# An encoder block on eight cores: the input RMSNorm moves from a stage of its own into the first channel pass of the conv projection

## The chip, the cores and the metric

The kernel runs on the 8 cores of one Trainium2 chip, the same program on each; a core computes one of the eight sequences of the batch (4096 positions, 1024 channels). Cores exchange nothing. The time of a run is that of its slowest core, in device microseconds (us). A core has five engines that work through queues of their own, in order, and wait for each other by semaphores: TensorE (PE: matmuls and transposes), VectorE (DVE), ScalarE (ACT), GpSimd (POOL) and SyncE (SP, which only issues DMAs here). POOL issues DMAs too.

## The reference, cut to what the change touches

```python
u = rms_norm(h, norm_mix_g[l])          # h is x; y = x * rsqrt(mean(x*x) + 1e-6) * g
proj = u @ w_in[l]
conv_a, conv_gate, q, k, v, gate_logits = jnp.split(proj, split_idx, axis=-1)
z = conv_a * jax.nn.sigmoid(conv_gate)
z = depthwise_conv(z, conv_dw_w[l], conv_dw_b[l])     # 31 taps along the sequence, per channel
z = jax.nn.silu(layer_norm(z, conv_ln_g[l], conv_ln_b[l]))
conv_out = z @ w_conv_out[l]
...
# windowed attention on q, k, v; gated sum of both branches; h = h + merged @ w_out
# h = h + ConvFFN(rms_norm(h)); output rms_norm(h)
```

## The kernel before

The program is a row of stages, each a block with a barrier at its end: the input norm, the conv pass, LayerNorm with the conv output projection and v, attention with q and k, the merge with the second norm, the FFN up-projection with its conv, and the down-projection with the last norm. Every stage writes its operations into the queues by a small scheduler (`Sched`): it keeps for each buffer who wrote and read it last, adds the semaphore waits that follow, and leaves the order on each engine exactly as the Python code calls the operations. So an operation runs after all those of its engine that were called earlier.

**The input norm.** `uT` holds the normalised input, transposed (channels on partitions, 8 blocks of 128, 4096 positions), in bf16; all stages read it. It is made from 32 row tiles of 128 positions. For tile i a DMA on SP's queue loads 512 KB of x into one of four buffers `xt`; `rms_stats` squares it on ScalarE with a sum (`t_junk`, `t_ssq`), takes the square root (`t_std`) there and the reciprocal on VectorE (`t_rstd`), and VectorE scales the tile into `xs` (bf16, two buffers); `rms_tr` transposes `xs` by eight 128x128 transposes on TensorE into one of the PSUM banks 0 and 1; `rms_back` copies the bank on VectorE into `uT`, times the norm's weight. `rms_stats` has a second form, `pool_pow`, which takes the root on POOL by two operations of one column (`t_std`, then `t_rstd` with a power of -0.5); the merge stage uses it, so that ScalarE needs no other table there.

**The conv pass.** It runs over eight blocks c of 128 channels. For each, POOL's queue issues the loads of two weight blocks (`wa`, `wg`, 256 KB each, double-buffered), VectorE builds 31 diagonal 128x128 matrices of the taps (`dg`), and ten steps follow. Step tt (under 8) projects 512 positions: 8 matmuls with `wa` into bank 0 or 1, 8 with `wg` into bank 2 or 3, a Sigmoid on ScalarE (`sg`), and a product on VectorE into `z`. The same step then does the depthwise conv of tile ct = tt - 2: 25 of the 31 taps as matmuls of `dg` with shifted `z` into one of banks 4 to 6, the other 6 as multiply-adds on VectorE on that bank, and a copy with bias on ScalarE into `yb`. After ten steps `yb` is stored to `y_scr` through SP's queue. In rows and traces every operation carries the line of its helper: L193 is ScalarE's, L196 `tensor_tensor`, L200 and L203 `tensor_scalar`, L207 the taps, L224 matmuls, L232 transposes, L239 DMAs.

Of the kernel before, what the change touches and what calls it, by code (L numbers as in the profile page):

```python
# [137 lines left out]
def build(debug=False, nphase=99):  # L138
# [33 lines left out]
    def dap(t, offset, dims):  # L172
        return bass.AP(tensor=t, offset=offset, ap=[list(d) for d in dims])

    top = ExitStack()
    with top:
# [4 lines left out]
        def sb(st, name, shape, dt):  # L181
            _cnt[0] += 1
            return st.enter_context(nc.sbuf_tensor("t%d_%s" % (_cnt[0], name), list(shape), dt))

        def ACT(out, in_, func, reads, writes, bias=None, scale=None, accum=None, multi=False):
            kw = {}
            if bias is not None:
                kw["bias"] = bias
            if scale is not None:
                kw["scale"] = scale  # L190
            if accum is not None:
                kw["accum_out"] = accum
            S.op("act", lambda e: e.activation(out=out, in_=in_, func=func, **kw), reads, writes, multi)  # L193
# [4 lines left out]
        def TS(out, in0, s1, op0, reads, writes, s2=None, op1=None, eng="dve", multi=False):  # L198
            if op1 is None:
                S.op(eng, lambda e: e.tensor_scalar(out=out, in0=in0, scalar1=s1, scalar2=None, op0=op0),  # L200
                     reads, writes, multi)
            else:
                S.op(eng, lambda e: e.tensor_scalar(out=out, in0=in0, scalar1=s1, scalar2=s2, op0=op0, op1=op1),  # L203
                     reads, writes, multi)
# [31 lines left out]
        def DMA(eng, pairs, sbuf_buf, reads, writes, multi=False):  # L236
            def fn(e, sem):
                for o, i in pairs:
                    e.dma_start(out=o, in_=i).then_inc(sem, 16)  # L239
            S.dma(eng, fn, len(pairs), sbuf_buf, reads, writes, multi)  # L240
# [41 lines left out]
        def rms_stats(src, srcB, i, tmp, pool_pow=False):  # L282
            junk, junkB, ssq, ssqB, std, stdB, rstd, rstdB, xs, xsB, TBs = tmp
            j = i % 2
            ACT(junk[:], src[:], AF.Square, [srcB], [junkB, ssqB[j]], accum=ssq[j][:])
            if pool_pow:
                TS(std[j][:], ssq[j][:], 1.0 / D, ALU.mult, [ssqB[j]], [stdB[j]], s2=1e-6, op1=ALU.add, eng="pool")
                TT(rstd[j][:], std[j][:], neghalf[:], ALU.pow, [stdB[j], constB], [rstdB[j]], eng="pool")
            else:
                ACT(std[j][:], ssq[j][:], AF.Sqrt, [ssqB[j], constB], [stdB[j]], bias=eps6[:], scale=1.0 / D)  # L290
                RECIP(rstd[j][:], std[j][:], [stdB[j]], [rstdB[j]])
            TS(xs[j][:], src[:], rstd[j][:], ALU.mult, [srcB, rstdB[j]], [xsB[j]])

        def rms_tr(i, tmp):
            xs, xsB, TBs = tmp[-3], tmp[-2], tmp[-1]
# [9 lines left out]
               cap(vcol(gcol), [[1, 8], [0, 128]]), ALU.mult,  # L305
               [PB[TB], vecsB], [uTB[i // 4]], multi=True)

        def rms_tmp(st, TBs):
            junk = sb(st, "junk", [128, D], BF16)
            ssq = [sb(st, "ssq%d" % i, [128, 1], F32) for i in range(2)]  # L310
            std = [sb(st, "std%d" % i, [128, 1], F32) for i in range(2)]
            rstd = [sb(st, "rstd%d" % i, [128, 1], F32) for i in range(2)]
            xs = [sb(st, "xs%d" % i, [128, D], BF16) for i in range(2)]
            return (junk, Buf(), ssq, [Buf(), Buf()], std, [Buf(), Buf()], rstd, [Buf(), Buf()], xs, [Buf(), Buf()], TBs)

        with ExitStack() as st:
            xt = [sb(st, "xt%d" % i, [128, D], F32) for i in range(4)]
            xtB = [Buf() for _ in range(4)]
            tmp = rms_tmp(st, (0, 1))
            for i in range(34):  # L320
                if i < 32:
                    DMA("sp", [(xt[i % 4][:], x_d[i * 128:(i + 1) * 128, :])], xtB[i % 4], (), [xtB[i % 4]])
                    rms_stats(xt[i % 4], xtB[i % 4], i, tmp)
                if 1 <= i <= 32:
                    rms_tr(i - 1, tmp)
                if i >= 2:
                    rms_back(i - 2, V_G1, tmp)
            if debug:
                DMA("sp", [(dap(u_dbg, 0, [[S_LEN, 128], [128 * S_LEN, 8], [1, S_LEN]]), uT[:])], uTB[0], uTB, [])
            S.drain_dmas()  # L330
            S.emit()
        if nphase <= 0:
            return nc

        yscrB = [Buf() for _ in range(8)]
        stW1 = ExitStack()
# [6 lines left out]
        with ExitStack() as st:  # L343
            z = [sb(st, "z%d" % i, [128, S_LEN + 30], BF16) for i in range(2)]
            zB = [[Buf() for _ in range(8)] for _ in range(2)]
            wa = [sb(st, "wa%d" % i, [128, 8, 128], BF16) for i in range(2)]
            wg = [sb(st, "wg%d" % i, [128, 8, 128], BF16) for i in range(2)]
            waB = [Buf(), Buf()]
            wgB_ = [Buf(), Buf()]
            dg = [sb(st, "dg%d" % i, [128, 31, 128], BF16) for i in range(2)]  # L350
            dgB = [Buf(), Buf()]
            sg = [sb(st, "sg%d" % i, [128, 512], F32) for i in range(2)]
            sgB = [Buf(), Buf()]
            yb = [sb(st, "yb%d" % i, [128, S_LEN], BF16) for i in range(2)]
            ybB = [Buf(), Buf()]
            for b in range(2):
                MEMSET(z[b][:], 0.0, zB[b])
            A_, G_, Y_ = (0, 1), (2, 3), (4, 5, 6)
            NPE_TAPS = 25
            for c in range(8):  # L360
                b = c % 2
                DMA("pool", [(wa[b][:], w_a_d[c])], waB[b], (), [waB[b]])
                DMA("pool", [(wg[b][:], w_g_d[c])], wgB_[b], (), [wgB_[b]])
                if c == 2:
                    DMA("pool", [(wco[:, 0:4], w_co_d[:, 0:4]), (wco[:, 4:8], w_co_d[:, 4:8])], wcoB, (), [wcoB])
                    DMA("pool", [(wgA[:, 0:4], w_gA_d[:, 0:4]), (wgA[:, 4:8], w_gA_d[:, 4:8])], wgAB, (), [wgAB])
                if c == 4:
                    DMA("pool", [(wv[:, 2 * q:2 * q + 2], w_v_d[:, 2 * q:2 * q + 2]) for q in range(4)], wvB, (), [wvB])
                TT(dg[b][:], cap(ident[:, 0:1], [[0, 31], [1, 128]]),
                   cap(vcol(V_CW + c * 31), [[1, 31], [0, 128]]), ALU.mult, [identB, vecsB], [dgB[b]])  # L370
                for step in range(10):
                    tt = step
                    if tt < 8:
                        tsl = slice(tt * 512, (tt + 1) * 512)
                        MM(bank(A_[tt % 2]), [(wa[b][:, kc, :], uT[:, kc, tsl]) for kc in range(8)],
                           [waB[b], uTB[tt]], [PB[A_[tt % 2]]])
                        MM(bank(G_[tt % 2]), [(wg[b][:, kc, :], uT[:, kc, tsl]) for kc in range(8)],
                           [wgB_[b], uTB[tt]], [PB[G_[tt % 2]]])
                        ACT(sg[tt % 2][:], bank(G_[tt % 2]), AF.Sigmoid, [PB[G_[tt % 2]]], [sgB[tt % 2]])
                        TT(z[b][:, 15 + tt * 512: 15 + (tt + 1) * 512], bank(A_[tt % 2]), sg[tt % 2][:], ALU.mult,  # L380
                           [PB[A_[tt % 2]], sgB[tt % 2]], [zB[b][tt]])
                    ct = step - 2
                    if 0 <= ct < 8:
                        rd = [dgB[b]] + [zB[b][t] for t in (ct - 1, ct, ct + 1) if 0 <= t < 8]
                        yk = Y_[ct % 3]
                        MM(bank(yk),
                           [(dg[b][:, k, :], z[b][:, ct * 512 + k: ct * 512 + k + 512]) for k in range(NPE_TAPS)],
                           rd, [PB[yk]])
                        for k in range(NPE_TAPS, 31):
                            STT(bank(yk), z[b][:, ct * 512 + k: ct * 512 + k + 512], vcol(V_CW + c * 31 + k),  # L390
                                bank(yk), ALU.mult, ALU.add, rd[1:] + [PB[yk], vecsB], [PB[yk]])
# [642 lines left out]
```

How the kernel before makes its waits and increments, by code:

```python
                def body(e, items=items):  # L120
                    for waits, fn, key in items:
                        for k, v in waits:
                            e.wait_ge(semobjs[k], v)
                        if fn is None:
                            continue
                        if key[0] == "e":
                            fn(e).then_inc(semobjs[key], 1)
                        else:
                            fn(e, semobjs[key])
# [107 lines left out]
            def fn(e, sem):  # L237
                for o, i in pairs:
                    e.dma_start(out=o, in_=i).then_inc(sem, 16)
```

## Time and profile before

| | us |
|---|---|
| runs before | 3483.24 and 3568.89, median 3526.07 |
| profiled execution | 3479.98 |
| its span, first to last instruction of the slowest core | 3478.4 |
| spans of the eight cores | 3458.2 to 3478.4 |
| busy, slowest core: TensorE | 3176.5 |
| VectorE | 1734.3 |
| ScalarE | 1005.2 |
| POOL | 346.6 |

The profile is of one execution, on the slowest core, core 5. Busy time is the time in which an engine works on an instruction; the end of a matmul is modelled, so the distance of starts tells more than a duration. In a timeline row come start, duration, engine, line, operation, what it writes and reads with shapes, how many like it in a row, and in brackets how long the engine was idle before and what ended that wait. A row of several merged instructions has one duration for all.

### The profile page before, as it was taken

Reading aid. Unit: us, or ns where it says so; the run is one execution under the profiler, and the core shown is the slowest. Engines: PE = TensorE matmul, PEld = TensorE weight load, DVE = VectorE, ACT = ScalarE, POOL = GpSimd, SP = SyncE. Lnnn points to the kernel's source line nnn. Section 1 sums busy time; section 2 is a strip of 40 time slices with the busy share of each in tenths; the row PEclk is TensorE's granted clock in tenths of the full one; section 3 lists DMA queues with packets and bytes.
Section 4 is the critical chain, followed back from the end, with each engine's and each line's share of the span. In section 5 each row is a group of like instructions: output and inputs, shape, how many; then the busy total and the mean of one; then the engine's idle time right before and its main releaser. Section 6 shows DMA issues by size and latency. Waiting matters only on the chain. (4 is left out here: it accounts for less than half of the span.)

```text
span 3478.4 us, 43995 instructions; the slowest of 8 cores (3458.2 to 3478.4 us)
## 1 busy us (share of the span) xinstructions
PE 3176.5 (91%) x15016; PEld 1427.9 (41%) x15016; DVE 1734.3 (50%) x2531; ACT 1005.2 (29%) x1682; POOL 346.6 (10%) x267
## 2 busy tenths in 40 slices
PE   3999999979999799998999869989999999997999
PEld 2444444434444344443434324434444444443444
DVE  7656655632222146545555614456666666662222
ACT  5111111123233234535444512222222222221111
POOL 0000000063442000000000023320000000000000
PEclk9999999989999886788687579999999999998999
DMA  6312000022120311111111065545111111215553
GB/s 198 62 35 55 19 19 19 13 85 72 57 81 36 67 25 20 37 25 37 22 29 25 4 169 167 158 122 103 37 47 45 43 49 37 55 31 164 196 179 133
DMA packets 151849, 241.51 MB, mean 69 GB/s; under 512 B 57296, under 2 KB 108624, under 8 KB 146256
## 3 DMA queue, kind: packets, MB, share of 16 engines
q1 hardware_dynamic: 135936, 198.32, 17.8%
q0 software_dynamic: 15696, 40.38, 7.3%
q8 instruction: 126, 2.06, 0.2%
q14 instruction: 91, 0.75, 0.1%
HBM read 188.66 MB, written 90.37 MB: 80 GB/s over the span
## 5 line engine op out<-in xcount | busy, mean ns | idle before, releaser
L207 DVE SCALAR_TENSOR_TENSOR ps<-t_z,t_vecs,ps 128x512 f32<-128x512 bf16 x384 | 289.8, 755 | 139.5 <-PE ps L224 105.4
L224 PE MATMUL ps<-t_z,t_dg 128*128 128x512 bf16 x1600 | 353.8, 379 | 0.0
L224 PE MATMUL ps<-t_uT,t_wua 128*128 128x512 bf16 x1408 | 334.1, 380 | 5.7 <-DMA t_wua<-w_ua 5.7
L224 PE MATMUL ps<-t_uT,t_wuv 128*128 128x512 bf16 x1408 | 334.3, 380 | 4.5 <-DVE t_uv L211 4.5
L224 PE MATMUL ps<-t_wd,t_actt 128*128 128x512 bf16 x1408 | 306.3, 381 | 23.6 <-DMA t_actt<-act_scr 23.6
L647 PE MATMUL ps<-t_pT,t_vb 128*65 128x128 bf16 (+2 forms) x1280 | 242.0, 318 | 42.3 <-DVE t_pT L196 32.3
L193 ACT ACTIVATE t_pT<-ps 128x512 bf16<-128x512 f32 (+1 forms) x404 | 226.7, 575 | 151.4 <-PE ps L224 125.4
L193 ACT ACTIVATE t_sa<-ps,t_vecs 128x512 f32<-128x512 f32 x176 | 121.0, 687 | 429.3 <-DVE ps L207 429.3
L211 DVE CAST t_uv<-ps 128x512 bf16<-128x512 f32 x176 | 122.1, 694 | 230.6 <-PE ps L224 230.6
L224 PEld LDWEIGHTS ps<-t_z,t_dg 128*128 128x128 bf16 x1600 | 155.4, 97 | 190.6
L224 PEld LDWEIGHTS ps<-t_wd,t_actt 128*128 128x128 bf16 x1408 | 138.3, 98 | 191.6 <-issue 27.0
L224 PE MATMUL ps<-t_uT,t_wq 128*128 128x512 bf16 x768 | 197.5, 404 | 15.1 <-DMA t_wq<-w_q 15.1
L224 PEld LDWEIGHTS ps<-t_uT,t_wua 128*128 128x128 bf16 x1408 | 138.0, 98 | 173.3 <-issue 8.2
L224 PEld LDWEIGHTS ps<-t_uT,t_wuv 128*128 128x128 bf16 x1408 | 138.0, 98 | 172.1 <-issue 7.0
L224 PE MATMUL ps<-t_wv,t_uT 128*128 128x512 bf16 x768 | 170.3, 382 | 17.1 <-ACT t_vt L193 17.1
L224 PE MATMUL ps<-t_uT,t_wk 128*128 128x512 bf16 x768 | 183.9, 383 | 0.0
L647 PEld LDWEIGHTS ps<-t_pT,t_vb 128*65 128x65 bf16 (+1 forms) x1280 | 124.7, 149 | 136.1 <-issue 127.7
L211 DVE CAST t_kT<-ps 128x512 bf16<-128x512 f32 x96 | 66.4, 692 | 223.3 <-PE ps L224 223.3
L193 ACT ACTIVATE t_yb<-ps,t_vecs 128x512 bf16<-128x512 f32 x64 | 44.0, 687 | 461.7 <-DVE ps L207 461.7
L196 DVE TENSOR_TENSOR t_pT<-t_pT,t_E 128x512 bf16<-128x512 bf16 (+1 forms) x340 | 134.4, 404 | 59.8 <-ACT t_pT L193 57.1
L224 PE MATMUL ps<-t_uT,t_wa 128*128 128x512 bf16 x512 | 133.1, 407 | 30.3 <-DVE t_z L196 22.4
L207 DVE SCALAR_TENSOR_TENSOR t_ab<-ps,t_vecs,t_sa 128x512 bf16<-128x512 f32 x176 | 132.2, 751 | 52.3 <-ACT t_sa L193 52.1
(116 smaller groups left out, 3977.1 us busy)
## 6 DMA issues: line engine op xcount, KB each, us to landing
t_xt<-x SPq DMA_DIRECT2D x64, 512.0 KB, 4.8
act_scr<-t_ab SPq DMA_DIRECT2D x22, 1024.0 KB, 3.9
t_actt<-act_scr SPq DMA_DIRECT2D x16, 1408.0 KB, 11.8
h_scr<-t_hT SPq DMA_DIRECT2D x32, 512.0 KB, 5.1
t_ht<-h_scr SPq DMA_DIRECT2D x32, 512.0 KB, 3.8
out<-t_ot SPq DMA_DIRECT2D x32, 512.0 KB, 2.7
v_scr<-t_vt SPq DMA_DIRECT2D x32, 390.0 KB, 3.0
y_scr<-t_yb SPq DMA_DIRECT2D x8, 1024.0 KB, 3.9
```

Of the source, the lines that this page charges most:

```text
L193: S.op("act", lambda e: e.activation(out=out, in_=in_, func=func, **kw), reads, writes, multi)
L196: S.op(eng, lambda e: e.tensor_tensor(out=out, in0=in0, in1=in1, op=op), reads, writes, multi)
L207: S.op("dve", lambda e: e.scalar_tensor_tensor(out=out, in0=in0, scalar=scalar, in1=in1, op0=op0, op1=op1), reads, writes, multi)
L211: S.op(eng, lambda e: e.tensor_copy(out=out, in_=in_), reads, writes, multi)
L224: ins = e.matmul(out, lhsT=l, rhs=r, start=(start and i == 0), stop=(stop and i == n - 1))
L647: S.op("pe", lambda e: e.matmul(out, lhsT=l, rhs=r_, start=start, stop=True, skip_group_check=True), reads, [PB[bkb]], True)
```

## The change

The stage of the input norm is removed. Its work is done inside the conv pass, in channel block c = 0 alone: ahead of the matmuls of step tt (0 to 7) the new function `rms_tile(tt)` writes the norm of the four row tiles that make up the 512 positions of that step. With it come these differences:

- x has two buffers `xt` instead of four; `loadx(i + 2)` is called right behind the statistics of tile i.
- The norm uses the `pool_pow` form, and in the new "lean" form the Square on ScalarE writes its unused squares into `xs` instead of `t_junk`, and the scaling of x into `xs` is done by POOL instead of VectorE (a `tensor_scalar` with a second factor of 1.0).
- All transposes go to one PSUM bank, 7, instead of two in turn.
- For c = 0, 28 taps are matmuls and 3 are on VectorE; for the other blocks it stays at 25 and 6.

```diff
-            ACT(junk[:], src[:], AF.Square, [srcB], [junkB, ssqB[j]], accum=ssq[j][:])
+            if junk is None:
+                ACT(xs[j][:], src[:], AF.Square, [srcB], [xsB[j], ssqB[j]], accum=ssq[j][:])
+            else:
+                ACT(junk[:], src[:], AF.Square, [srcB], [junkB, ssqB[j]], accum=ssq[j][:])
...
-            TS(xs[j][:], src[:], rstd[j][:], ALU.mult, [srcB, rstdB[j]], [xsB[j]])
+            if junk is None:
+                TS(xs[j][:], src[:], rstd[j][:], ALU.mult, [srcB, rstdB[j]], [xsB[j]], s2=1.0, op1=ALU.mult,
+                   eng="pool")
+            else:
+                TS(xs[j][:], src[:], rstd[j][:], ALU.mult, [srcB, rstdB[j]], [xsB[j]])
...
-        with ExitStack() as st:
-            xt = [sb(st, "xt%d" % i, [128, D], F32) for i in range(4)]
-            xtB = [Buf() for _ in range(4)]
-            tmp = rms_tmp(st, (0, 1))
-            for i in range(34):
-                if i < 32:
-                    DMA("sp", [(xt[i % 4][:], x_d[i * 128:(i + 1) * 128, :])], xtB[i % 4], (), [xtB[i % 4]])
-                    rms_stats(xt[i % 4], xtB[i % 4], i, tmp)
-                if 1 <= i <= 32:
-                    rms_tr(i - 1, tmp)
-                if i >= 2:
-                    rms_back(i - 2, V_G1, tmp)
...
-            NPE_TAPS = 25
+            xt = [sb(st, "xt%d" % i, [128, D], F32) for i in range(2)]
+            xtB = [Buf(), Buf()]
+            tmp0 = rms_tmp(st, (7, 7), lean=True)
+
+            def loadx(i):
+                if i < 32:
+                    DMA("sp", [(xt[i % 2][:], x_d[i * 128:(i + 1) * 128, :])], xtB[i % 2], (), [xtB[i % 2]])
+
+            def rms_tile(tt):
+                for k in range(6):
+                    i = 4 * tt + k
+                    if k < 4:
+                        rms_stats(xt[i % 2], xtB[i % 2], i, tmp0, pool_pow=True)
+                        loadx(i + 2)
+                    if k >= 2:
+                        rms_back(i - 2, V_G1, tmp0)
+                    if 1 <= k <= 4:
+                        rms_tr(i - 1, tmp0)
+
+            loadx(0)
+            loadx(1)
             for c in range(8):
                 b = c % 2
+                NPE_TAPS = 28 if c == 0 else 25
...
                 for step in range(10):
                     tt = step
+                    if c == 0 and tt < 8:
+                        rms_tile(tt)
```

How the queues change is shown at two places, in the order in which each engine takes its instructions. On ScalarE, in the conv pass from step 2 of block c = 0; `t_sg` is the Sigmoid, `t_yb` the copy of a finished conv tile, and the brackets name the engines (`s_...`) or DMAs (`d...`) waited for. Before:

```order
L193 ACTIVATE t_sg<-ps 128x512 [waits s_pe,s_dve,s_act]
L193 ACTIVATE t_yb<-ps,t_vecs 128x512 [waits s_dve,d5]
L193 ACTIVATE t_sg<-ps 128x512 [waits s_pe,s_act]
L193 ACTIVATE t_yb<-ps,t_vecs 128x512 [waits s_dve]
L193 ACTIVATE t_sg<-ps 128x512 [waits s_pe,s_act]
```

The same place in the changed kernel, where `t_xs,t_ssq` is the Square of the norm:

```order
L193 ACTIVATE t_sg<-ps 128x512 [waits s_pe,s_dve]
L193 ACTIVATE t_yb<-ps,t_vecs 128x512 [waits s_dve,d5]
L193 ACTIVATE t_xs,t_ssq<-t_xt 128x1024 [waits d6,s_pool,s_act]
L193 ACTIVATE t_xs,t_ssq<-t_xt 128x1024 [waits d7,s_pool,s_act]
L193 ACTIVATE t_xs,t_ssq<-t_xt 128x1024 [waits d6,s_pe,s_pool,s_act]
L193 ACTIVATE t_xs,t_ssq<-t_xt 128x1024 [waits d7,s_pe,s_pool,s_act]
L193 ACTIVATE t_sg<-ps 128x512 [waits s_pe]
L193 ACTIVATE t_yb<-ps,t_vecs 128x512 [waits s_dve]
```

Four Squares now stand between the `yb` copy of one step and the Sigmoid of the next. On TensorE, the same stretch before, from the conv of step 2 to that of step 3:

```order
L224 MATMUL ps<-t_z,t_dg 128x512 [waits s_dve]
L224 MATMUL ps<-t_z,t_dg 128x512 x24
L224 MATMUL ps<-t_uT,t_wa 128x512 x8
L224 MATMUL ps<-t_uT,t_wg 128x512 [waits s_act]
L224 MATMUL ps<-t_uT,t_wg 128x512 x7
```

And in the changed kernel, where L232 are the transposes of `xs`:

```order
L224 MATMUL ps<-t_z,t_dg 128x512 x28
L232 MATMUL ps<-t_ident,t_xs 128x128 [waits s_pool]
L232 MATMUL ps<-t_ident,t_xs 128x128 x7
L232 MATMUL ps<-t_ident,t_xs 128x128 [waits s_pool,s_dve]
L232 MATMUL ps<-t_ident,t_xs 128x128 x7
L232 MATMUL ps<-t_ident,t_xs 128x128 [waits s_pool,s_dve]
L232 MATMUL ps<-t_ident,t_xs 128x128 x7
L232 MATMUL ps<-t_ident,t_xs 128x128 [waits s_pool,s_dve]
L232 MATMUL ps<-t_ident,t_xs 128x128 x7
L224 MATMUL ps<-t_uT,t_wa 128x512 [waits s_dve]
L224 MATMUL ps<-t_uT,t_wa 128x512 x7
```

The 32 transposes of a step, which wait for POOL and VectorE, stand between one step's conv and the next step's projection.

## Rows read from the trace of the kernel before

**Rows 1.** Page, engines: busy us, share of the span, instructions.
```profile
PE 3176.5 (91%) x15016; PEld 1427.9 (41%) x15016; DVE 1734.3 (50%) x2531; ACT 1005.2 (29%) x1682; POOL 346.6 (10%) x267
```

**Rows 2.** Windows: us, busy PE, PEld, DVE, ACT, POOL, granted clock, DMA share, GB/s.
```profile
0.00:82.00 82.00, 32.37 (x256) 24.77 (x256) 65.44 (x105) 46.48 (x97) 0.97 (x6) 1.00 0.69 209
104.00:130.00 26.00, 26.00 (x122) 11.69 (x120) 14.98 (x20) 2.35 (x4) 0.00 (x0) 1.00 0.00 1
```

**Rows 3.** Groups by shape, 0 to 82 us: busy us, mean ns, idle before.
```profile
L196 DVE TENSOR_TENSOR t_uT<-ps,t_vecs 128x1024 bf16<-128x1024 bf16 x32 | 38.9, 1217 | 0.1
...
L200 DVE TENSOR_SCALAR t_xs<-t_xt,t_rstd 128x1024 bf16<-128x1024 f32 x32 | 24.1, 753 | 5.9 <-DVE t_rstd L214 5.1 <-PE ps L232 0.6
```

**Rows 4.** Timeline at the end of the norm stage: start us, duration us, engine.
```profile
79.81 1.01 PE L232 MATMUL ps<-t_ident,t_xs 128*128 128x128 bf16 x8 [1.12 <-DVE t_uT L196]
...
83.37 3.50 DVE L217 MEMSET t_z<- 128x4126 bf16 x1 [1.21 <-PEq L112]
...
88.77 3.57 PE L224 MATMUL ps<-t_uT,t_wa 128*128 128x512 bf16 x8 [7.95 <-DMA t_wa<-w_a]
...
92.14 2.59 PE L224 MATMUL ps<-t_uT,t_wg 128*128 128x512 bf16 x8
...
94.57 1.89 PE L224 MATMUL ps<-t_uT,t_wa 128*128 128x512 bf16 x8
```

**Rows 5.** Timeline of one step of the conv pass, c = 0.
```profile
106.88 1.89 PE L224 MATMUL ps<-t_uT,t_wa 128*128 128x512 bf16 x8
107.16 5.05 DVE L207 SCALAR_TENSOR_TENSOR ps<-t_z,t_vecs,ps 128x512 f32<-128x512 bf16 x6 [3.92 <-PE ps L224]
...
112.36 0.69 ACT L193 ACTIVATE t_yb<-ps,t_vecs 128x512 bf16<-128x512 f32 x1 [9.92 <-DVE ps L207]
112.95 0.59 ACT L193 ACTIVATE t_sg<-ps 128x512 f32<-128x512 f32 x1
...
115.74 1.89 PE L224 MATMUL ps<-t_uT,t_wa 128*128 128x512 bf16 x8
```

**Rows 6.** Timeline of the merge stage: one norm in the `pool_pow` form.
```profile
2064.95 1.06 ACT L193 ACTIVATE t_junk<-t_hT 128x1024 bf16<-128x1024 f32 x1 [4.05 <-DVE t_hT L196]
...
2066.28 0.19 POOL L203 TENSOR_SCALAR t_std<-t_ssq 128x1 f32<-128x1 f32 x1 [3.15 <-ACT t_junk L193]
...
2066.61 0.56 POOL L196 TENSOR_TENSOR t_rstd<-t_std,t_neghalf 128x1 f32<-128x1 f32 x1
...
2067.28 0.75 DVE L200 TENSOR_SCALAR t_xs<-t_hT,t_rstd 128x1024 bf16<-128x1024 f32 x1 [2.42 <-POOL t_rstd L196]
```

**Rows 7.** Groups by shape on POOL, whole span: busy us, mean ns.
```profile
L196 POOL TENSOR_TENSOR t_mg<-t_tm,t_mAt 128x512 bf16<-128x512 f32 x64 | 72.8, 1154 | 118.7 <-DVE t_tm L196 118.6
...
L196 POOL TENSOR_TENSOR t_tnF<-t_yt,t_mean 128x4096 f32<-128x4096 bf16 x8 | 64.5, 8057 | 192.2 <-ACT t_s_ L193 100.3 <-ACT t_s L193 91.9
...
L276 POOL IOTA t_iot<- 128x448 int32 x1 | 0.5, 546 | 0.5 <-DVE t_DW L211 0.5
L273 POOL IOTA t_iot<- 128x128 int32 x1 | 0.2, 239 | 0.4 <-POOLq L139 0.4
```

**Rows 8.** By tile, 512 KB loads: `t_ht` (last stage), then `t_xt` after 2058 us.
```profile
DMA to landing us min/median/max: 3.4/3.8/13.9
...
DMA to landing us min/median/max: 3.9/4.4/6.3
```

**Rows 9.** Timeline at the start of channel block c = 1.
```profile
161.99 1.89 PE L224 MATMUL ps<-t_uT,t_wa 128*128 128x512 bf16 x8
...
167.22 4.28 DVE L196 TENSOR_TENSOR t_dg<-t_ident,t_vecs 128x3968 bf16<-128x3968 bf16 x1
...
172.26 3.46 PE L224 MATMUL ps<-t_uT,t_wa 128*128 128x512 bf16 x8 [3.20 <-DVE t_z L196]
```

**Rows 10.** Timeline at the start of the program, ScalarE.
```profile
7.56 1.28 ACT L193 ACT_TABLE_LOAD   x1 [7.56 <-DMA t_xt<-x]
8.85 1.06 ACT L193 ACTIVATE t_junk<-t_xt 128x1024 bf16<-128x1024 f32 x1
```

More of the change, by code:

```diff
@@ L306, in rms_back, with rms_tmp @@
                [PB[TB], vecsB], [uTB[i // 4]], multi=True)
-        def rms_tmp(st, TBs):
-            junk = sb(st, "junk", [128, D], BF16)
+        def rms_tmp(st, TBs, lean=False):
+            junk = None if lean else sb(st, "junk", [128, D], BF16)
             ssq = [sb(st, "ssq%d" % i, [128, 1], F32) for i in range(2)]
@@ L314, in rms_tmp @@
             return (junk, Buf(), ssq, [Buf(), Buf()], std, [Buf(), Buf()], rstd, [Buf(), Buf()], xs, [Buf(), Buf()], TBs)
-        with ExitStack() as st:
-            xt = [sb(st, "xt%d" % i, [128, D], F32) for i in range(4)]
-            xtB = [Buf() for _ in range(4)]
-            tmp = rms_tmp(st, (0, 1))
-            for i in range(34):
-                if i < 32:
-                    DMA("sp", [(xt[i % 4][:], x_d[i * 128:(i + 1) * 128, :])], xtB[i % 4], (), [xtB[i % 4]])
-                    rms_stats(xt[i % 4], xtB[i % 4], i, tmp)
-                if 1 <= i <= 32:
-                    rms_tr(i - 1, tmp)
-                if i >= 2:
-                    rms_back(i - 2, V_G1, tmp)
[L328 to L333, printed above, removed]
         yscrB = [Buf() for _ in range(8)]
@@ L394, in build @@
                 DMA("sp", [(y_scr.ap()[c * 128:(c + 1) * 128, :], yb[b][:])], ybB[b], [ybB[b]], [yscrB[c]])
+            if debug and nphase <= 1:
+                DMA("sp", [(dap(u_dbg, 0, [[S_LEN, 128], [128 * S_LEN, 8], [1, S_LEN]]), uT[:])], uTB[0], uTB, [])
             S.drain_dmas()
```

## The prediction

> **What bounds the kernel now.** I read the page's engine table first: TensorE is busy for 91% of the span [rows 1], so the reader should ask of each edit whether it takes time from TensorE or gives it an idle stretch. Next come two stretches by window. In the first 82 us TensorE is busy for 32.4 us, VectorE for 65.4 us; in the conv pass, 104 to 130 us, TensorE is busy for all 26.00 us and VectorE for 15.0 [rows 2]. The input norm is therefore a stage in which TensorE mostly waits, and the conv pass a stage in which it never does. The groups of the first stage say why: per row tile VectorE does an `xs` scaling of 0.753 us and a scaled copy into `uT` of 1.217 us, 32 times each [rows 3], while the next stage stands behind a barrier. Then the timeline at the hand-over: the last transposes start at 79.81 us, the first conv matmul at 88.77 us, after 7.95 us of idle time that ended with the DMA of `wa` [rows 4]. So 88.77 us pass before the first conv matmul. Last, one step of the first channel pass (c = 0): from 106.88 to 115.74 us is 8.86 us for 41 matmuls (8 + 8 + 25), 0.216 us each, back to back [rows 5]. Channel pass c = 1 starts its matmuls at 161.99 us [rows 9].
>
> **What the change removes.** The stage of 88.77 us goes, with its barrier and the late load of `wa`. Its work (32 Squares, 32 `xs`, 256 transposes, 32 copies, 32 loads of x) moves into c = 0, four row tiles ahead of each of the eight steps.
>
> **What decides the price: the order of the queues.** The engines work in order, and nothing of the norm of tile tt is written ahead of the end of step tt-1. On ScalarE the four Squares of a tile stand behind the `yb` copy of the step before, which waits for VectorE's taps, which wait for the last matmul of that step's conv. On TensorE the transposes stand behind that conv, and the next `wa` matmuls behind the transposes and the `uT` copies. So from the third step on TensorE has nothing to do from the end of one conv until the norm of the next tile is finished, except 32 short transposes. The overlap is in the text of the loop, not in the queues.
>
> **One step, from the start of its first Square (time 0).** Square, its accumulator read, the two small POOL operations and their hand-overs take 2.33 us: from 2064.95 to 2067.28 in the later stage that already has the POOL form [rows 6]; of this 1.00 us runs from the start of `t_std` to the start of the scaling. Then POOL does `xs`, which the trace does not show on POOL. Bounds: POOL's two-input operations cost 1.154 us for 512 elements and 8.057 us for 4096, that is 1.93 ns an element and 0.17 us fixed, 2.14 us for 1024; iota, with no input, costs 0.239 us for 128 and 0.546 us for 448, 0.96 ns an element, 1.10 us for 1024 [rows 7]. One input is half of two, and half of 1.93 is iota's 0.96: 0.17 + 1024 x 0.96 ns = 1.15 us. I take 1.2 us, bounds 1.10 and 2.14. (On VectorE it was 0.753 us [rows 3].)
>
> The Trainium skill, GPSIMD Engine Reference, § 4.1 Engine selection, says that elementwise work belongs on VectorE, GPSIMD being about twice as slow with two inputs and roughly at line rate with one, and its § 3.1 gives 1.03 cycles an element for light bodies. At that page's 1.2 GHz 1024 elements are an estimated 0.88 us, and by that price the sum below would be 3561. No run here shows it yet.
>
> First `xs` ends at 2.33 + 1.2 = 3.53. The second follows 0.1 + 1.0 + 1.2 later, at 5.83. There are only two `xt` buffers, so the loads of the third and fourth row tile are issued when POOL has read the first and second, 0.15 after (hand-overs in [rows 5, 6] take 0.1 to 0.3): 3.68 and 5.98. Loads of 512 KB took 3.4 to 13.9 us, median 3.8, in the last stage and 3.9 to 6.3, median 4.4, in the later x loads [rows 8]; I take 4.0, bounds 3.4 and 6.3. So the third Square starts at 7.78, its `xs` ends at 7.78 + 3.53 = 11.31; the fourth load lands at 9.98, its sum of squares reaches POOL at 10.08 + 1.33 = 11.41, just as POOL is free, and the fourth `xs` ends at 13.61. Transposes with hand-overs 1.26 (eight took 1.01 [rows 4]), the `uT` copy 1.22 [rows 3], hand-over 0.14: 2.6. The `wa` matmuls start at 16.2. The single PSUM bank for the transposes hardly matters: `xs` comes more slowly than the 2.5 us that it imposes.
>
> After such a wait TensorE starts slowly. The first 16 matmuls at 88.77 us took until 94.57, 5.80 us instead of 3.45: about eleven at 0.42 us, the 1.2 GHz level, the rest at 0.216, the 2.4 GHz level (read from the spacing; the granted clock reads 1.00 on both sides of this place [rows 2]). Then the conv: 28 x 0.216 = 6.05. Then the way back to the next Square: 0.28 to VectorE's first tap (106.88 to 107.16), three taps at 5.05 / 6 = 0.84, 0.15 to `yb`, 0.59 until ScalarE takes the next one: 3.55 [rows 5]. A step is 16.2 + 5.8 + 6.05 + 3.55 = 31.6 us, where it was 8.86.
>
> **The sum.** The first Square starts at 8.85 as before, after the first load and the table load of 1.28 us [rows 10]. VectorE's two clearings of `z` (3.50 us each [rows 4]) and `dg` (4.28 [rows 9]), formerly after the hand-over, are finished by about 17.5 us and hide under the first tile. The first `wa` matmul starts at 25.1, the 16 end at 30.9, Sigmoid with a table load, another 1.28, is through 2.3 later; second tile 33.2 + 16.2 = 49.4, its matmuls end at 55.2, 0.9 to the next Square; third tile starts at 56.1 + 16.2 = 72.3 and its conv ends at 84.2; Square of step 3 at 87.7, four steps of 31.6 later at 214.1 that of step 7; its conv ends at 214.1 + 16.2 + 11.85 = 242.2; the last two convs, 12.1, bring the start of c = 1 to 254.3. It was 161.99: **+92 us**. Given back: at the first boundary TensorE waited 3.20 us for `z` at 172.26 behind 18 late taps and `dg` [rows 9]; with three taps a tile that shrinks to about a microsecond and a slow restart goes with it, -3. Net +89. The profiled execution took 3479.98 us (span 3478.4): 3569 us, +2.6%. That execution lies 46 us under the median of the two runs shown (3483 and 3569, themselves 86 us apart); I forecast against it, not against the median.
>
> At no cost: 24 more conv matmuls (5.2 us of TensorE) are in the 6.05 already, as are 24 fewer taps; Square writing into `xs` replaces an equal write; `wa` and `wg` of c = 1 now queue on POOL behind the last `xs` (about 228 us) and have 25 us until they are needed, where they were issued at the hand-over; without that cover they would cost some 5 us. SP has only x loads in this stretch, so nothing is queued behind them but the `y_scr` store at the end of c = 0.
>
> **Bounds.** Per step: `xs` three times on the path, so 1.10 instead of 1.2 gives -0.3 and 2.14 gives +2.8; the load once, -0.6 or +2.3; a fast TensorE start -2.35, all 16 slow +1.1. Eight steps: 3569 - 26 = 3543, and 3569 + 50 = 3619.
>
> **Rivals.**
> *TensorE stays fast.* The four bursts of transposes might keep it at the higher level: 8 x 2.35 = 19 us less, 3550. Against it: in the first stage exactly such bursts came every 2.1 us and eight still took 1.01 us to the end [rows 4], so I give it 0.08. The Trainium skill, TensorE: Matmul & The Clock Gate, § HAM oscillation — how this bites in real kernels, describes bursts with waits between that begin slow each time; by that rule this rival falls.
> *POOL dear.* `xs` at the two-input price, 2.14: POOL then sets the pace, 8 x 2.8 = +23, 3592. For it: every streaming arithmetic row of POOL here costs that. Against: they read two operands. 0.11.
> *It hides after all, and the kernel is not slower.* If ScalarE and POOL prepared a tile during the preceding conv, TensorE would do only its work after the first tile at 25.1: 8 x 3.45 + 8 x 6.05 + 28 x 0.43 (eight transposes are 1024 columns, at 0.216 us for 512) = 88, c = 1 at 113, 49 us earlier and 3 more given back: 3428, -1.5%. It decides at a step of 31.6 - 89 / 8 = 20.5 us: below that the change pays. For it: ScalarE and POOL are almost idle in the pass (2.35 and 0.00 us busy in 26 [rows 2]). Against it: the order of ScalarE's queue. 0.05. Even then it is less than 2%, because 73 us of the old stage is all there is to win beyond the first tile.
>
> **How the numbers follow.** Serial as worked out 0.76 (of it 0.03 under 3550), POOL dear 0.11, TensorE fast 0.08, hidden 0.05. A measurement here tells 2% from no change, 70 us on 3480. Slower by more: 0.73 + 0.11 = 0.84. Within: 0.03 + 0.08 + 0.05, less 0.02 for a hidden case that also shortens the start: 0.14. Faster: 0.02. The range 3540 to 3620 holds all but the hidden case and unforeseen ones.
>
> **What would show it.** In the changed profile c = 1 starts near 254 us; the timeline of c = 0 shows steps of about 32 us in which each Square group starts just after a `yb`; TensorE's share in 60 to 240 us is under half; `xs` on POOL is 1.1 to 1.3 us; third and fourth Square wait for the DMA of `xt`. I am wrong if Squares run while a conv runs, if `xs` is over 2 us, or if the steps are near 20 us.

## The result and the profile after

The changed kernel takes 3573.19 us (median) against 3484.57 us for the kernel before, 1.0256 times as long, 95% interval 1.0243 to 1.0269. The ratio leaves out executions in which one half of the chip was disturbed; the medians contain some. The profiled execution of after took 3571.57 us (span 3570.0), that of before 3479.98: 91.6 us more, where +89 had been forecast.

TensorE's share falls from 91% to 89% [rows 1] although its busy time hardly moves: the engine waits longer. The page's engine table of after, busy us, share, instructions:

```profile
PE 3178.8 (89%) x15040; PEld 1429.7 (40%) x15040; DVE 1692.4 (47%) x2443; ACT 993.1 (28%) x1649; POOL 412.7 (12%) x363
```

The waiting is in c = 0. By window (length, busy us of PE, PEld, DVE, ACT, POOL, granted clock, DMA share, GB/s), after from 60 to 240 us:

```profile
60.00:240.00 180.00, 87.52 (x430) 43.55 (x428) 44.87 (x45) 33.24 (x59) 46.03 (x75) 0.67 0.23 68
```

Every engine is idle for half of this stretch or more, TensorE included, where before it was busy for 26.00 of 26 us [rows 2]; the granted clock is 0.67 there and was 1.00. No engine is the bound: a chain through all of them is. One step in the timeline of after (start us, duration, engine, and in brackets the wait and what ended it), to be read beside [rows 5]:

```profile
109.57 3.57 PE L224 MATMUL ps<-t_uT,t_wa 128*128 128x512 bf16 x8 [1.48 <-DVE t_uT L196]
...
114.98 6.22 PE L224 MATMUL ps<-t_z,t_dg 128*128 128x512 bf16 x28
121.31 2.47 DVE L207 SCALAR_TENSOR_TENSOR ps<-t_z,t_vecs,ps 128x512 f32<-128x512 bf16 x3 [4.67 <-PE ps L224]
123.87 0.69 ACT L193 ACTIVATE t_yb<-ps,t_vecs 128x512 bf16<-128x512 f32 x1 [8.04 <-DVE ps L207]
124.46 1.04 ACT L193 ACTIVATE t_xs<-t_xt 128x1024 bf16<-128x1024 f32 x1
126.81 1.12 POOL L203 TENSOR_SCALAR t_xs<-t_xt,t_rstd 128x1024 bf16<-128x1024 f32 x1 [0.18 <-POOL t_rstd L196]
...
128.07 1.01 PE L232 MATMUL ps<-t_ident,t_xs 128*128 128x128 bf16 x8 [6.88 <-POOL t_xs L203]
...
132.33 1.06 ACT L193 ACTIVATE t_xs<-t_xt 128x1024 bf16<-128x1024 f32 x1 [5.70 <-DMA t_xt<-x]
...
139.68 1.22 DVE L196 TENSOR_TENSOR t_uT<-ps,t_vecs 128x1024 bf16<-128x1024 bf16 x1 [1.27 <-PE ps L232]
141.05 3.47 PE L224 MATMUL ps<-t_uT,t_wa 128*128 128x512 bf16 x8 [1.48 <-DVE t_uT L196]
```

The reader follows the baton down: conv, taps, `yb`, and only in the row under `yb` the first Square of the next tile (124.46). From there 16.6 us pass to the next `wa` (141.05), in which TensorE does its four groups of transposes and waits 6.88 us for POOL's first `xs`; the third Square waits 5.70 us for its load of x. Nothing of the norm in this timeline overlaps a conv except the loads. The waits of TensorE and of ScalarE from 60 to 240 us (waiter, releaser: us in all, times, the longest) say it in sums:

```profile
PE ps L232 <- POOL t_xs L203: 73.3, 17, 6.9
PE ps L232 <- DVE t_uT L196: 10.4, 7, 1.5
...
ACT t_sg L193 <- PE ps L224: 64.8, 6, 11.5
ACT t_yb L193 <- DVE ps L207: 40.2, 5, 8.0
ACT t_xs L193 <- DMA t_xt<-x: 34.4, 9, 5.7
```

At the start of c = 1 (timeline of after, beside [rows 9]) the wait of 3.20 us for `z` has become 0.62:

```profile
259.22 1.89 PE L224 MATMUL ps<-t_uT,t_wa 128*128 128x512 bf16 x8
...
266.91 1.89 PE L224 MATMUL ps<-t_uT,t_wa 128*128 128x512 bf16 x8 [0.62 <-DVE t_z L196]
...
275.77 1.89 PE L224 MATMUL ps<-t_uT,t_wa 128*128 128x512 bf16 x8
```

c = 1 starts 97.2 us later than before (259.22 - 161.99). From there to the fourth `wa` group of c = 1 before needed 20.70 us (161.99 to 182.69) and after 16.55 (259.22 to 275.77), so 4.1 us come back, and the rest of the span, 1.5 us, lies elsewhere.

### The profile page after: what moved, and what is told of

It reads as the page before. It is cut to its first block and busy times, and to the rows that moved or that the text cites. A ratio compares the mean times of both kernels' runs of the same rounds, so it can differ in the third digit from the quotient of the medians.

```text
span 3570.0 us, 44050 instructions; the slowest of 8 cores (3547.7 to 3570.0 us)
## 1 busy us (share of the span) xinstructions
PE 3178.8 (89%) x15040; PEld 1429.7 (40%) x15040; DVE 1692.4 (47%) x2443; ACT 993.1 (28%) x1649; POOL 412.7 (12%) x363
## 5 line engine op out<-in xcount | busy, mean ns | idle before, releaser
L207 DVE SCALAR_TENSOR_TENSOR ps<-t_z,t_vecs,ps 128x512 f32<-128x512 bf16 x360 | 271.7, 755 | 158.8 <-PE ps L224 126.8
L660 PE MATMUL ps<-t_pT,t_vb 128*65 128x128 bf16 (+2 forms) x1280 | 234.1, 311 | 49.7 <-DVE t_pT L196 40.4
L224 PE MATMUL ps<-t_uT,t_wa 128*128 128x512 bf16 x512 | 141.6, 427 | 31.6 <-DVE t_z L196 19.8
L232 PE MATMUL ps<-t_ident,t_xs 128*128 128x128 bf16 x512 | 51.9, 263 | 130.9 <-POOL t_xs L203 107.6
```

Of the source, the lines that this page charges most:

```text
L207: S.op("dve", lambda e: e.scalar_tensor_tensor(out=out, in0=in0, scalar=scalar, in1=in1, op0=op0, op1=op1), reads, writes, multi)
L224: ins = e.matmul(out, lhsT=l, rhs=r, start=(start and i == 0), stop=(stop and i == n - 1))
L232: ins = e.transpose(o, i, ident)
L660: S.op("pe", lambda e: e.matmul(out, lhsT=l, rhs=r_, start=start, stop=True, skip_group_check=True), reads, [PB[bkb]], True)
```

## The experiments

All start from the changed kernel. What each did to c = 0 is read from the timeline: the first `wa` matmul, the step (a quarter of the way from the `wa` group of step 3 to that of step 7), and the start of c = 1, each on the slowest core (e5: core 5). The edits are shown shortened, with some numbers put in for names.

| kernel | first `wa`, us | step, us | c = 1 starts | time to before |
|---|---|---|---|---|
| before | 88.77 | 8.86 | 161.99 | 1 |
| after | 33.22 | 31.5 | 259.22 | 1.0256 |
| e6, scaling on VectorE | 39.01 | 37.7 | 311.52 | 1.0404 |
| e5, four x buffers | 29.79 | 28.4 | 237.72 | 1.0204 |
| e7, filled waits | 33.13 | 30.4 | 251.75 | 1.0240 |
| e11, 31 taps | 33.03 | 29.8 | 251.95 | (two runs) |
| e4, start mended | 25.05 | 30.8 | 249.77 | 1.0231 |
| e1, statistics ahead of conv | 35.37 | 23.8 | 218.11 | 1.0140 |
| e2, and transposes inside conv | 34.71 | 12.9 | 147.76 | 0.9938 |
| e3, and start mended, 26 taps | 28.07 | 12.5 | 136.14 | 0.9915 |
| e8, e3 with 25 taps | 28.03 | 12.3 | 135.18 | 0.9923 |
| e9, e3 with its start mended again | 23.32 | 11.3 | 125.80 | 0.9885 |
| e10, e9 with 25 taps | 21.72 | 11.9 | 127.04 | 0.9891 |

The two last columns go together: e9's c = 1 starts 36.2 us earlier than before's, 2.4 us more come back at the boundary (125.80 to its fourth `wa` group at 144.06 is 18.26 us, where before needed 20.70), and the traced spans differ by 38.5 us (3478.4 and 3439.9).

The steps of the serial kernels differ from core to core: 30.7 to 31.7 us over the eight cores in after, and 30.7 to 31.7 in e4, whose edit leaves the step alone. So a difference of less than 1 us between them tells nothing; in e1, e2, e3, e8, e9 and e10 the eight cores agree within 0.1 us.

**Is it the order of the queues?** e1 writes the statistics of tile tt+1 behind the Sigmoid of step tt, ahead of its conv, with four buffers for x and four for `xs`; the transposes stay ahead of `wa`:

```diff
-                    rms_tile(tt)
+                    for k in range(4): trans(4 * tt + k)
 (behind the write of z, ahead of the conv)
+                    for k in range(4): stats(4 * (tt + 1) + k)
```

> The changed kernel with one thing different in the order: the statistics (Square, POOL's root and scaling, the next x load) of tile tt + 1 are written behind the Sigmoid of step tt, ahead of that step's conv and yb copy. That needs four xt and four xs buffers (xs in a weight buffer that is still empty); transposes and uT copies stay where they are, in one PSUM bank, ahead of the wa matmuls. Theory (the order of the queues decides): Squares run while the conv runs; between the end of a conv and the next wa matmul only the taps and the transpose/copy chain are left, about 2.8 + 4 x 1.9 = 10.4 us where it was 19.5, a step of about 20 us where it was 31.4, c = 1 starts near 188 us instead of 259; 3500 to 3520 us. Rival (scaling on POOL is too dear, or the work does not fit beside the conv whatever the order): the step stays above 28 us, 3555 us or more.

Measured 3530.9 us, 1.014 [1.0121, 1.0158], steps of 23.8 us. The rival's 3555 and more is refuted: the same work in another order takes 41 us off. Not all of that is the order, which needs four buffers for x and four for `xs`: four x buffers in the old order (e5 below) bring steps of 28.4 us and 1.0204, some 18 us. And 10 to 30 us of the expected gain are missing. The timeline of e1 shows where (`t_wv` holds its four `xs` buffers, in a weight buffer that is still empty):

```profile
104.59 6.22 PE L224 MATMUL ps<-t_z,t_dg 128*128 128x512 bf16 x28
105.34 1.05 ACT L193 ACTIVATE t_wv<-t_xt 128x1024 bf16<-128x1024 f32 x1
110.65 0.61 PE L232 MATMUL ps<-t_ident,t_wv 128*128 128x128 bf16 x8
110.92 2.47 DVE L207 SCALAR_TENSOR_TENSOR ps<-t_z,t_vecs,ps 128x512 f32<-128x512 bf16 x3 [4.67 <-PE ps L224]
113.30 1.22 DVE L196 TENSOR_TENSOR t_uT<-ps,t_vecs 128x1024 bf16<-128x1024 bf16 x1
114.66 1.01 PE L232 MATMUL ps<-t_ident,t_wv 128*128 128x128 bf16 x8 [3.41 <-DVE t_uT L196]
...
122.13 3.57 PE L224 MATMUL ps<-t_uT,t_wa 128*128 128x512 bf16 x8 [1.48 <-DVE t_uT L196]
```

The Square now runs inside the conv (105.34), and the first transposes start directly behind it (110.65). But their `uT` copy stands behind the three taps in VectorE's queue (110.92 to 113.30), each further transpose waits for the copy before it, and TensorE is slow again afterwards. So the queue order on ScalarE was one part of the chain, worth at most the 4.6 us a step between e5 (28.4) and e1 (23.8), as the four `xs` buffers were not tried alone; the order on TensorE and VectorE is the larger part, as the next run shows.

e2 takes that out too: the conv's matmuls are cut into four pieces, with one transpose group and the next statistics behind each, the statistics another tile ahead and two PSUM banks for the transposes.

```diff
+   cut = [0, 6, 13, 20, 28]
+   for k in range(4):
+       MM(bank(yk), taps[cut[k]:cut[k + 1]], ...)
+       trans(nxt[k]); stats(nxt[k] + 4)
```

> As e1, and also the transposes and uT copies of tile tt + 1 stand inside the conv of step tt (after 6, 13, 20 and 28 taps), in two PSUM banks in turn, ahead of that conv's taps on VectorE; statistics run one more tile ahead. The conv tiles of c = 0 use two banks instead of three. Theory: TensorE waits for nothing after the first three tiles, a step is its own work, 3.45 + 6.05 + 4 x 0.43 = 11.2 us, c = 1 starts near 124 us, 3430 to 3445 us, 1.2 to 1.5% faster than the kernel before. Rival (contention of POOL, ScalarE and VectorE beside TensorE, or POOL's 9 us a tile, sets the pace): steps of 14 us or more, 3460 us or more.

Measured 3458 to 3461 us, 0.9938 [0.9916, 0.9959], steps of 12.9 us: below before, but some 15 us over the expectation and at the edge of the rival's. The step is 10.9 us shorter than e1's; what the second PSUM bank does alone was not tried. Two places of its timeline pay:

```profile
34.71 3.57 PE L224 MATMUL ps<-t_uT,t_wa 128*128 128x512 bf16 x8 [7.11 <-DMA t_wa<-w_a]
...
73.03 1.23 DVE L196 TENSOR_TENSOR t_uT<-ps,t_vecs 128x1024 bf16<-128x1024 bf16 x1 [0.95 <-PE ps L232]
74.40 1.89 PE L224 MATMUL ps<-t_uT,t_wa 128*128 128x512 bf16 x8 [1.48 <-DVE t_uT L196]
```

The weights of c = 0 are issued from POOL's queue, and the first statistics now stand ahead of them there: TensorE waits 7.11 us for them. And the last transposes come at the end of the conv, so in each step `wa` waits 1.48 us for the last copy.

**What makes the serial chain long?** e6 puts the scaling back on VectorE, where one takes 0.75 us:

```diff
-  TS(xs[j][:], src[:], rstd[j][:], ALU.mult, ..., s2=1.0, op1=ALU.mult, eng="pool")
+  TS(xs[j][:], src[:], rstd[j][:], ALU.mult, ...)
```

> The changed kernel with the scaling into xs back on VectorE (0.753 us there, 1.118 on POOL); all else as it was. Rival (the move to POOL is what costs): three times 0.4 to 0.7 us less per step, 10 to 17 us less, 3555 to 3563 us. Theory (the order decides): on VectorE the scaling of the third row tile, which waits for its load, stands ahead of the first uT copy, and the single bank holds the second transposes until that copy is done; the chain gets about 3 us longer per step, 3585 to 3600 us.

Measured 3622 us, 1.0404 [1.0381, 1.0428]: 6.2 us a step more, twice what was expected, and the opposite of the rival's. The shorter instruction makes the longer chain:

```profile
162.12 0.75 DVE L200 TENSOR_SCALAR t_xs<-t_xt,t_rstd 128x1024 bf16<-128x1024 f32 x1 [5.29 <-POOL t_rstd L196]
162.79 1.22 DVE L196 TENSOR_TENSOR t_uT<-ps,t_vecs 128x1024 bf16<-128x1024 bf16 x1
164.16 1.01 PE L232 MATMUL ps<-t_ident,t_xs 128*128 128x128 bf16 x8 [7.50 <-DVE t_uT L196]
165.43 1.06 ACT L193 ACTIVATE t_xs<-t_xt 128x1024 bf16<-128x1024 f32 x1 [4.59 <-PE ps L232]
```

VectorE reaches the third scaling first and waits 5.29 us for its statistics, that is for the load; the first `uT` copy (162.79) stands behind it, the second transposes (164.16) behind that copy, and the fourth Square (165.43) behind those, because Square writes into the `xs` buffer that they read. POOL was the better place for `xs`, by what stands behind it.

e5 gives x four buffers (`xt` 4, `loadx(i + 4)`):

> The changed kernel with four xt buffers instead of two, so the four loads of a tile are issued a step ahead; all else as it was. Theory: the third and fourth Square wait for no DMA, POOL's 2.26 us per row tile sets the pace, the way from the first Square to the wa matmuls shrinks from 15.9 to about 12.9 us, eight times 3 us: 3545 to 3555 us. The serial chain stays, steps of about 28.5 us. Rival (loads are hidden anyway or PSUM bank 7 is the pace): 3565 us or more.

Measured 3551.7 to 3553.2 us, 1.0204 [1.0181, 1.0227], as expected. On core 5 the `wa` groups of steps 3 to 7 start at 99.55, 127.70, 157.12, 185.50 and 213.34 us, 28.4 a step. The two buffers cost 3 us a step. From 60 to 220 us no Square waits for a load any more; the third waits for the first transposes, whose `xs` buffer it writes into:

```profile
118.96 1.06 ACT L193 ACTIVATE t_xs<-t_xt 128x1024 bf16<-128x1024 f32 x1 [2.66 <-PE ps L232]
```

e7 fills TensorE's waits with matmuls whose result is thrown away, ahead of each group of transposes (24, 4, 8 and 4 of them):

```diff
+   n = (24, 4, 8, 4)[k - 1]
+   MM(bank(Y_[(tt - 2) % 3]), [(wa[0][:, kc % 8, :], uT[:, kc % 8, 0:512]) for kc in range(n)], ...)
    rms_tr(i - 1, tmp0)
```

> The changed kernel with matmuls whose result is thrown away added in TensorE's waits (24, 4, 8 and 4 ahead of the four groups of transposes of a tile, from the second tile on). Theory: TensorE is at the lower rate at the start of each step because it waited; kept busy, the 16 matmuls with wa and wg take 3.45 us instead of about 5.4 and the transposes 0.61 instead of 1.01, 7 x 2 to 3 us less: 3550 to 3560 us with 280 matmuls more. Rival (the slow start has another cause, or the fillers delay the transposes): 3571 us or more.

Measured 3563 to 3567 us, 1.024 [1.0220, 1.0261]. The interval overlaps that of after, so by time alone it is inconclusive; c = 1 starts 7.5 us earlier on the same core, half of the least that was expected. (Over the eight cores the product `z` of step 7 starts 9.8 us earlier on the mean, 230.3 instead of 240.2.) The windows and the timeline of e7 show two of its steps, 105.53 and 135.19:

```profile
105.53:115.04 9.51, 9.45 (x43) 4.29 (x45) 0.69 (x1) 0.60 (x1) 0.00 (x0) 1.00 0.05 18
...
135.19:147.50 12.31, 12.09 (x43) 4.93 (x45) 0.69 (x1) 0.60 (x1) 0.00 (x0) 0.77 0.01 2
```

```profile
105.53 1.89 PE L224 MATMUL ps<-t_uT,t_wa 128*128 128x512 bf16 x8 [1.48 <-DVE t_uT L196]
...
135.19 3.57 PE L224 MATMUL ps<-t_uT,t_wa 128*128 128x512 bf16 x8 [1.48 <-DVE t_uT L196]
```

In three of seven steps (76.88, 105.53, 197.81) the eight `wa` matmuls took 1.89 us, and their `wa` and `wg` groups together show a granted clock of 1.00; in the four others `wa` took 3.4 to 3.57 us, and the two groups show 0.50 to 0.69. So in these steps the slow start goes with the clock, and work in the wait can prevent it; why it did so in three steps alone is open. The record of the clock does not tell all: at the first `wa` and `wg` of after (33.22 to 39.40 us) and of before (88.77 to 94.57) it reads 1.00, although `wa` took 3.57 us.

e11 leaves VectorE no taps in c = 0 (`NPE_TAPS = 31 if c == 0 else 25`), which shortens the way from the conv back to the next Square:

> The changed kernel with all 31 taps of c = 0 on TensorE, none on VectorE; all else as it was. Theory: the chain from a conv to the next Square loses three taps and a hand-over (2.5 us) and gains three matmuls (0.65): steps of 29.5 us instead of 31.4, 6 of them in full: 3559 to 3563 us, although TensorE gets 24 matmuls more. Rival (the pace of a step is set by TensorE's own work, or by the loads of x): 3573 to 3578 us.

Two executions, 3564.8 and 3571.2 us, give no interval and lie between the expectation (up to 3563) and the rival's 3573. The trace does tell: steps of 29.8 us, 29.1 to 30.1 over the eight cores where after has 30.7 to 31.7, and c = 1 at 251.95, 7.3 us earlier than after. The 2.47 us of the three taps leave the step, 0.65 of matmuls join it, as a chain with no slack requires.

**What was slow at the start?** In after the first `wa` came at 33.22 us instead of 25.1. Its timeline:

```profile
9.80 3.50 DVE L217 MEMSET t_z<- 128x4126 bf16 x1 [0.81 <-issue]
10.49 7.00 POOL L203 TENSOR_SCALAR t_std<-t_ssq 128x1 f32<-128x1 f32 x1 [6.87 <-ACT t_xs L193]
13.22 4.23 DVE L196 TENSOR_TENSOR t_dg<-t_ident,t_vecs 128x3968 bf16<-128x3968 bf16 x1
17.70 0.57 POOL L196 TENSOR_TENSOR t_rstd<-t_std,t_neghalf 128x1 f32<-128x1 f32 x1 [0.21 <-POOL t_std L203]
```

POOL's first one-column operation is recorded with 7.00 us, where 0.19 is usual [rows 6]. It ends at 17.49, as VectorE's `dg` does (17.45). e4 clears only the borders of `z` and builds `dg` behind the first tile's copies:

```diff
-   MEMSET(z[b][:], 0.0, zB[b])
+   MEMSET(z[b][:, 0:15], 0.0, ...); MEMSET(z[b][:, S_LEN + 15:S_LEN + 30], 0.0, ...)
+   (the TT that builds dg moves behind rms_tile(0))
```

> The changed kernel, with only the 15 columns at each end of z cleared and dg built behind the first four uT copies; all else as it was. Theory (the first POOL operation waited for VectorE's long operations): its first t_std takes 0.19 us instead of 7.00, the first wa matmul starts about 6 to 7 us earlier, 3562 to 3568 us. Rival (a first-use cost on POOL): t_std still takes about 7 us, and the time is unchanged, 3571 to 3575.

```profile
9.77 0.19 POOL L203 TENSOR_SCALAR t_std<-t_ssq 128x1 f32<-128x1 f32 x1 [6.14 <-ACT t_xs L193]
```

The same operation takes 0.19 us, the first `wa` comes at 25.05, where the prediction had put it, and the executions took 3561.6 and 3563.2 us (1.0231 [1.0209, 1.0253]), at the lower end of what was expected. That `dg` alone is enough to hold POOL shows in e3, whose start is:

```profile
21.73 5.10 DVE L196 TENSOR_TENSOR t_dg<-t_ident,t_vecs 128x3968 bf16<-128x3968 bf16 x1
22.78 4.11 POOL L203 TENSOR_SCALAR t_std<-t_ssq 128x1 f32<-128x1 f32 x1
...
28.07 3.27 PE L224 MATMUL ps<-t_uT,t_wa 128*128 128x512 bf16 x8 [7.58 <-DMA t_wa<-w_a]
```

`t_std` starts inside `dg` and ends with it (26.89 and 26.83). Whether the clearing of `z` holds POOL as well was not tried alone, but the rows speak for it: in after `t_std` starts 2.73 us before `dg` does, beside the second clearing, and in e1 3.54 us before it, yet all seven kernels with the old start end it at 17.49 or 17.50 us. In e1:

```profile
9.69 7.81 POOL L203 TENSOR_SCALAR t_std<-t_ssq 128x1 f32<-128x1 f32 x1 [7.28 <-ACT t_wv L193]
```

The Trainium skill, SBUF — State Buffer, § Who interferes with whom, says that a VectorE instruction with two inputs in SBUF and a GpSimd instruction that reads SBUF exclude each other, the second standing still until the first is done; `dg` has two such inputs, and e3's 4.11 us agree. The Trainium skill, GPSIMD Engine Reference, § 2.1 Instruction dispatch, offers another cause, some 6 us at the first call of freshly loaded code; e4's 0.19 us for the first `t_std` speaks against it here.

**Does it pay when it does overlap?** e3 is e2 with e4's start and 26 taps on TensorE; e8 is e3 with 25 taps.

> As e2, with 26 taps on TensorE in c = 0 instead of 28, only the 15 columns at each end of z cleared instead of all of it, and dg built behind the first four uT copies instead of ahead of them. Theory: 2 x 8 x 0.216 = 3.5 us less TensorE work, and the first POOL operation, which took 7.00 us while VectorE built z and dg, takes 0.19, so the first wa matmul comes some 7 us earlier: 3420 to 3435 us. Rival (the 7 us are a first-use cost of POOL): the first POOL operation still takes about 7 us, 3430 to 3445 us.

> As e3 with 25 taps on TensorE, 6 on VectorE, in c = 0 as in the other blocks. Theory: TensorE's step is 3.45 + 5.40 + 1.7 = 10.6 us, VectorE's 0.7 + 4 x 1.22 + 5.05 = 10.6 us with hand-overs more, so VectorE becomes the bound and nothing is won over e3: within 5 us of e3. Rival (TensorE alone sets the pace): 1.7 us less than e3.

e3 measured 3451 to 3454 us, 0.9915 [0.9898, 0.9933], worse than both readings expected: the rows above show `dg` now holding a later `t_std`, and the weights arriving 7.58 us late behind the statistics. e8 measured 0.9923 [0.9894, 0.9952], the same within the noise, as expected; but its step, 12.3 us on every core against 12.5, is one matmul shorter, which speaks for the rival (1.7 us less in all is too little for these times to tell). e9 mends three places: the weight loads stand ahead of the first statistics in POOL's queue, `dg` is built in step 1, and the transposes follow after 2, 8, 14 and 20 of 26 taps.

```diff
+   DMA("pool", wa), DMA("pool", wg), then stats(0..3)
-   cut = [0, 6, 13, 20, 26]
+   cut = [0, 2, 8, 14, 20, 26]
```

> As e3, mended at the three places where the traces of e2 and e3 show TensorE waiting: the loads of wa and wg stand on POOL's queue ahead of the first four statistics instead of behind them; dg is built in step 1 instead of ahead of the second tile; the transposes stand after 2, 8, 14 and 20 of the 26 conv taps instead of the last ones behind the whole conv, so the last uT copy is over when the conv is. Theory (TensorE's own work is the pace, POOL's 2.26 us a row tile until the third step): first wa matmul near 22 us instead of 28, steps of 10.9 us instead of 12.5, c = 1 near 118 us instead of 136: 3432 to 3442 us. Rival (something else beside the conv holds it): 3447 us or more.

Measured 3439.8 to 3441.8 us, 0.9885 [0.9869, 0.9900], as expected: 1.15% less than before and 3.6% less than after. Window and timeline of e9:

```profile
60.00:105.00 45.00, 44.28 (x297) 22.93 (x296) 36.12 (x41) 19.26 (x34) 26.89 (x43) 1.00 0.52 145
```

```profile
69.98 1.46 PE L224 MATMUL ps<-t_z,t_dg 128*128 128x512 bf16 x6
70.25 1.23 DVE L196 TENSOR_TENSOR t_uT<-ps,t_vecs 128x1024 bf16<-128x1024 bf16 x1 [0.34 <-PE ps L232]
71.62 1.89 PE L224 MATMUL ps<-t_uT,t_wa 128*128 128x512 bf16 x8 [0.18 <-DVE t_uT L196]
```

TensorE is busy for 44.28 of 45 us at a granted clock of 1.00, and the last copy runs beside the last six taps, so `wa` waits 0.18 us. Its c = 1 comes at 125.80, not at the expected 118: step 11.3 instead of 10.9, and in the first steps POOL still needs 2.26 us a row tile and stands once under `dg` (a `t_std` of 4.11 us at 46.80). e10 is e9 with 25 taps, to see whether TensorE's matmuls are now what counts:

> As e9 with 25 taps on TensorE and 6 on VectorE in c = 0, as in the other blocks. If VectorE has room beside four uT copies a step: 1.7 us faster than e9. If VectorE (0.7 + 4.9 + 5.05 us a step against TensorE's 10.6) is the bound then: 0 to 8 us slower than e9.

Measured 3441.7 to 3444.7 us, 0.9891 [0.9873, 0.9908], and steps of 11.9 us on every core, where e9 has 11.3: one matmul fewer gains nothing. The window of e10, then TensorE's waits (waiter, releaser: us in all, times, the longest) in e10 from 60 to 107 us and, last, in e9 from 60 to 105:

```profile
60.00:107.00 47.00, 43.07 (x290) 22.23 (x289) 38.68 (x44) 17.82 (x32) 25.77 (x42) 1.00 0.46 133
...
PE ps L232 <- DVE t_uT L196: 3.2, 4, 0.8
PE ps L224 <- DVE t_uT L196: 0.7, 4, 0.2
...
PE ps L224 <- DVE t_uT L196: 0.7, 4, 0.2
```

VectorE, which gets the tap, is busy for 38.68 of 47 us, and TensorE's transposes now wait 0.8 us in each step for a `uT` copy, a wait that e9 does not have.

## Why the prediction was right, and where it was off

**The order of the queues** was the main step, and it held: Squares start just behind `yb`, none runs during a conv, and e1 and e2, which change the order and add the buffers that it needs, give the time back (four x buffers alone gave 3 of the 18.6 us that a step loses from after to e2). The step of 31.6 us measured 31.47 (109.57 to 235.44, four steps). The sign that third and fourth Square wait for the load of x came in 9 of 12 cases from 60 to 240 us.

**The terms of a step.** From the first Square to `wa` 16.2 was worked out; 16.6 and 15.9 were read. The scaling on POOL, 1.2 with bounds 1.10 and 2.14, is 1.118 us, next to the lower bound, so one input costs about half of two there and "POOL dear" falls. By operation and tile, after (ns min/median/max, first and last start us, form):

```profile
L203 POOL TENSOR_SCALAR t_xs<-t_xt,t_rstd x32: 1117/1118/1122, 18.4 to 231.6; 128x1024 bf16<-128x1024 f32 x32
```

The estimate of 0.88 us from the Trainium skill (GPSIMD Engine Reference, § 3.1 Elementwise — side-by-side cycle accounting) was below it: the sum by that page was 3561, the kernel took 3571.57. Loads taken at 4.0 us have a median of 3.7. The 16 matmuls of a step, from the first `wa` to the conv, took 4.75 to 6.17 us in steps 2 to 7, 5.4 on the mean, not 5.80, and never the fast 3.45: the rival "TensorE stays fast" falls. The way back from the conv took 3.43 us (3.55).

**The start** was the step that failed: the two clearings of `z` and `dg` were to "hide under the first tile". They ended at 17.45 us, as forecast, and cost VectorE's chain nothing, but held POOL, which the prediction put at nothing: `t_std` took 7.00 us instead of 0.19. The first `wa` came 8.1 us late, and e4 gives back 9.4 us at c = 1. Against it stands the table load of 1.28 us ahead of the first Sigmoid, which isn't there: in after the first `sg` runs at 39.51 us with no table load ahead of it, the one at the start of the program serving Square and Sigmoid. These two, with some tenths in the first steps, put the `wa` of the third tile at 78.55 instead of 72.3.

**The end.** c = 1 was forecast at 254.3 and came at 259.22, 4.9 late: 6.2 from the start, a little back from the steps. At the boundary 3 us were to come back; 4.1 did. The weights of c = 1 were issued at 232.65 (forecast 228) and nothing waited for them at 259. With the 1.5 us that lie elsewhere that makes +91.6 instead of +89. The total is nearer than its terms, and that is luck: the start alone was off by 8.1 us, and the table load that did not come, shorter steps and the boundary took most of it back.

**The rival in which it hides** was told with c = 1 at 113 and 3428 us. The change as written is far from it, at 31.5 us a step against the 20.5 that would decide. e9 shows that the mechanism is real once the text is written for it (125.80, 3441), and that the rival's claim that even then less than 2% is to be had was right.

## What to carry to other kernels

Two pieces of work that stand in one loop overlap only where no engine's queue has the one behind the end of the other: look on each engine for the row above the first instruction of the moved work, and follow who waits for whom back to the loop's start. To get the overlap, write the statistics a tile or two ahead, with the buffers that this takes, cut the long matmul group and put the transposes between its pieces, and keep weight loads ahead of waiting work on the queue that issues them. Choose an engine by what stands behind the instruction in its queue, not by the instruction's duration alone (e6).

## What the hardware showed that was not expected

A POOL operation on one column, 0.19 us alone, took 7.00 us in after and 4.11 us in e3, each time until VectorE's 128x3968 bf16 TENSOR_TENSOR was done. The other way round, that TENSOR_TENSOR, 4.23 to 4.29 us elsewhere in these rows, took 5.10 us in e3 and 4.61 in e9, where it began 0.97 and 0.47 us before a POOL scaling of x was over (at 22.70 and 46.72); that VectorE waited for POOL there is read from these times and was not tried alone. The granted clock fell to 0.67 in a stretch where TensorE was busy for half of the time, and thrown-away matmuls kept it at 1.00 in three steps of seven. A load of ScalarE's table that had been counted for Sigmoid after Square did not occur.
